# Layer 0's MLP ends with latents, then the context's halves in other banks; layer 1 begins on latents with native branch units

## The edit

The last four units of layer 0's MLP run on the latents' 256 columns; their context halves follow into banks 4, 6, 7 and the first unit's bank, the first before the sum of the latents' norm and three after it. The norm after the MLP, the gated addition, the norm before the mixer and the modulation run on the latents alone. Layer 1's first eight units (g0 a0 g1 a1 c0 h0 c1 h1) run natively on `y`, so the latents need no split before them and these weights none at all; kv kr q0 q1 b0 b1 follow as split products. Between the native units, the context's sums, norm, gated addition and modulation are made, and both streams are split before kv. Some semaphores are merged to make room. The diff, cut to its core:

```diff
-NATIVE = range(U_RGELU, U_RGELU + KT)
+L1_NATIVE = 8
+U_L2B = U_L2 + L2_UNITS
+NATIVE = [*range(U_RGELU, U_RGELU + KT), *range(U_L2B, U_L2B + L1_NATIVE)]
...
+LATE = 4
+LATE_UNITS = [U_L2B - LATE + j for j in range(LATE)]
...
+    def native_block(u, src, k, T):
+        w = raw_ring[:, UNIT_AT[u] % RAW_SLOTS, k * P:(k + 1) * P]
+        return nc.tensor.matmul(bank(u % BANKS, T), w, src[:, k, 0:T], start=(k == 0), stop=(k == KT - 1))
+
+    def native(pe, u, src, T):
+        native_open(pe, u)
+        for k in range(KT):
+            last = native_block(u, src, k, T)
...
+    def first_natives(pe, u, src, T, first):
+
+        for v in range(u, u + FIRST):
+            native_open(pe, v)
+        for k in range(KT):
+            first(k)
+            for v in range(u, u + FIRST):
+                last = native_block(v, src, k, T)
+                if k == KT - 1:
+                    last.then_inc(unit_done, 1)
...
+        with pe.Fori(0, QUARTERS - late) as i:
+            quarter(i, KT)
+        if late:
+            quarter(QUARTERS - 1, KT - LATE)
+            for j in range(LATE):
+                u = LATE_UNITS[j]
+                pe.wait_ge(lo_ready, SPLIT[u] + 1)
+                pe.wait_ge(drained[u % BANKS], u // BANKS)
+                half_unit(u, bank(u % BANKS), LAT).then_inc(unit_done, 1)
+            late_half(pe, 0)
+
+    def half_unit(u, to, c):
+
+        s = SPLIT[u] % SPLIT_SLOTS
+        for k in range(KT):
+            w_hi, w_lo = hi_ring[:, s, k * P:(k + 1) * P], lo_ring[:, s, k * P:(k + 1) * P]
+            nc.tensor.matmul(to[:, c], w_hi, hid_hi[:, k, c], start=(k == 0), stop=False)
+            nc.tensor.matmul(to[:, c], w_hi, hid_lo[:, k, c], start=False, stop=False)
+            last = nc.tensor.matmul(to[:, c], w_lo, hid_hi[:, k, c], start=False, stop=(k == KT - 1))
+        return last
+
+    LATE_BANKS = [4, 6, 7, LATE_UNITS[0] % BANKS]
+
+    def late_half(pe, j):
+
+        if j == 3:
+            wait_drained(pe, LATE_UNITS[0])
+        half_unit(LATE_UNITS[j], bank(LATE_BANKS[j]), CONTEXT).then_inc(flag("late_half"), 1)
+
+    def late_sum_pe(pe, m):
+        for k in range(KT):
+            pe.wait_ge(flag("ctx_squares"), KT * (m + 1) + k + 1)
+            last = nc.tensor.matmul(bank(6, SEQ), ones[:, :], sq[:, k, CONTEXT], start=(k == 0), stop=(k == KT - 1))
+        last.then_inc(flag("ctx_sum"), 1)
+
+    def late_squares_act(act, m, blocks, src):
+        for k in blocks:
+            if m:
+                act.wait_ge(flag("late_updated"), k + 1)
+            elif k >= KT - LATE:
+                act.wait_ge(flag("late_added"), k - (KT - LATE) + 1)
+            else:
+                wait_drained(act, LATE_UNITS[0] - (KT - LATE) + k)
+            nc.scalar.activation(sq[:, k, CONTEXT], src[:, k, CONTEXT], ACT.Square).then_inc(flag("ctx_squares"), 1)
+
+    def late_rstd_act(act, link, m):
+        act.wait_ge(flag("ctx_sum"), m + 2)
+        exp_set()
+        link(nc.scalar.activation(stat[:, CONTEXT], bank(6, SEQ), ACT.Ln, bias=eps[:, 1:2], scale=1.0 / D))
+        exp_set()
+        nc.scalar.activation(rstd[:, CONTEXT], stat[:, CONTEXT], ACT.Exp, scale=-0.5).then_inc(flag("ctx_rstd"), 1)
+
+    def late_scaled_act(act, link):
+        for k in range(KT):
+            act.wait_ge(flag("ctx_normed"), KT + k + 1)
+            link(nc.scalar.activation(y[:, k, CONTEXT], normed[:, k % 2, CONTEXT], ACT.Identity, scale=coef[:, 1, 1, k, 1:2],
+                                      bias=coef[:, 1, 0, k, 1:2]))
+            nc.scalar.activation(x_hi[:, k, CONTEXT], y[:, k, CONTEXT], ACT.Copy).then_inc(split_hi, 1)
+
+    def late_added_dve(dve):
+        for j in range(LATE):
+            k = KT - LATE + j
+            dve.wait_ge(flag("late_half"), j + 1)
+            nc.vector.tensor_tensor(y[:, k, CONTEXT], bank(LATE_BANKS[j])[:, CONTEXT], y[:, k, CONTEXT], ALU.add).then_inc(flag("late_added"), 1)
+
+    def late_gated_dve(dve, link):
+        dve.wait_ge(flag("ctx_rstd"), 2)
+        for k in range(KT):
+            link(nc.vector.tensor_tensor(normed[:, k % 2, CONTEXT], y[:, k, CONTEXT], rstd[:, CONTEXT], ALU.mult))
+            nc.vector.scalar_tensor_tensor(x[:, k, CONTEXT], normed[:, k % 2, CONTEXT], coef[:, 0, 5, k, 1:2], x[:, k, CONTEXT],
+                                           ALU.mult, ALU.add).then_inc(flag("late_updated"), 1)
+
+    def late_scaled_dve(dve, s):
+
+        def lo(k):
+            dve.wait_ge(split_hi, KT * (s + 1) + k + 1)
+            nc.vector.tensor_tensor(x_lo[:, k, CONTEXT], y[:, k, CONTEXT], x_hi[:, k, CONTEXT].bitcast(F32), ALU.subtract).then_inc(x_ready, 1)
+
+        dve.wait_ge(flag("ctx_rstd"), 3)
+        for k in range(KT):
+            nc.vector.tensor_tensor(normed[:, k % 2, CONTEXT], x[:, k, CONTEXT], rstd[:, CONTEXT], ALU.mult).then_inc(flag("ctx_normed"), 1)
+            if k:
+                lo(k - 1)
+        lo(KT - 1)
 
...
+                W = SEQ if u in LATE_UNITS else T
                 wait_unit(dve, u)
-                nc.vector.tensor_tensor(y[:, j, 0:T], bank(u % BANKS, T), y[:, j, 0:T], ALU.add).then_inc(drained[u % BANKS], 1)
+                nc.vector.tensor_tensor(y[:, j, 0:W], bank(u % BANKS, W), y[:, j, 0:W], ALU.add).then_inc(drained[u % BANKS], 1)
...
+    ORDERS = [ORDER, ORDER[0:4] + ORDER[8:12] + ORDER[4:8] + ORDER[12:14]]
+    ABOVE = {5: 8, 6: 9, 7: 10}
+    LATE_SUMS = [2, 5]
+    LATE_ACT = {2: "lat_hi", 3: "rstd", 4: "squares", 6: "scaled"}
+    LATE_DVE = {2: "lat_lo", 3: "gated", 6: "scaled"}
...
-            first_units(pe, L.base, x_hi, x_lo, T, lambda k: pe.wait_ge(x_ready, KT * (L.split + 1) + k + 1))
+            first_natives(pe, L.base, y, T, lambda k: pe.wait_ge(flag("normed_f32"), KT * L.split + k + 1))
         else:
             lat_halves(pe, L.base, lambda k: pe.wait_ge(x_ready, KT * (L.split + 1) + k + 1))
-        for j, name in enumerate(ORDER):
-            if j >= done:
+        for j, name in enumerate(L.order):
+            if j >= done and L.base + j in NATIVE:
+                native(pe, L.base + j, y, T)
+                if j in LATE_SUMS:
+                    late_sum_pe(pe, LATE_SUMS.index(j))
+            elif j >= done:
+                if l and j == L1_NATIVE:
+                    pe.wait_ge(x_ready, KT * (L.split + 2))
                 unit(pe, L.base + j, x_hi, x_lo, L.width(name))
-            if j == KV_SUM:
+            if j == L.kv_sum:
                 if l == 0:
...
+        def late_act(j):
+            step = LATE_ACT.get(j) if l else None
+            if step == "lat_hi":
+                for k in range(KT):
+                    nc.scalar.activation(x_hi[:, k, LAT], y[:, k, LAT], ACT.Copy).then_inc(flag("ctx_hi"), 1)
+            if step == "rstd":
+                late_rstd_act(act, link, 0)
+            if step == "squares":
+                late_squares_act(act, 1, range(KT), x)
+            if step == "scaled":
+                late_rstd_act(act, link, 1)
+                late_scaled_act(act, link)
+
...
-            next_lo(dve, u)
-            if j == KV_SUM + 2:
+            if u not in NATIVE:
+                next_lo(dve, u)
+            elif j in ABOVE:
+                lo_split(dve, L.base + ABOVE[j])
+            step = LATE_DVE.get(j) if l else None
+            if step == "lat_lo":
+                for k in range(KT):
+                    dve.wait_ge(flag("ctx_hi"), KT + k + 1)
+                    nc.vector.tensor_tensor(x_lo[:, k, LAT], y[:, k, LAT], x_hi[:, k, LAT].bitcast(F32), ALU.subtract)
+            if step == "gated":
+                late_gated_dve(dve, link)
+            if step == "scaled":
+                late_scaled_dve(dve, L.split)
...
-                T = TB if L.l else SEQ
-                squares_act(act, L.norm, T, x, "x_updated", L.updated - KT)
-                norm_rstd_act(act, link, L.norm, T, 1)
-                modulated_act(act, L.split, T, L.l, 0, None if L.l else "pre_mix")
+                squares_act(act, L.norm, SEQ, x, "x_updated", L.updated - KT)
+                norm_rstd_act(act, link, L.norm, SEQ, 1)
+                modulated_act(act, L.split, SEQ, L.l, 0, None if L.l else "pre_mix")
+                if L.l:
+                    late_squares_act(act, 0, range(KT - LATE, KT), y)
...
-                gated_dve(dve, link, L.norm + 3, L.T, L.l, 5)
+                gated_dve(dve, link, L.norm + 3, SEQ, L.l, 5)
+                if L.l == 0:
+                    late_added_dve(dve)
...
-                mlp_pe(pe, 2 + L.l, L.base + L2_IN + 3 + KT, L.T, L.split + 2)
-                norm_pe(pe, L.norm + 3, L.T)
+                mlp_pe(pe, 2 + L.l, L.base + L2_IN + 3 + KT, L.T, L.split + 2, late=L.l == 0)
+                norm_pe(pe, L.norm + 3, SEQ)
+                if L.l == 0:
+                    for j in range(1, LATE):
+                        late_half(pe, j)
```

(103 more changed lines are left out.)

36 lines of the change are left out of this document (22 added, 14 removed).

## What the kernel has to compute

```python
for i in range(DEPTH):
    last = i == DEPTH - 1
    ml, mc = modulation(c, w_mod[i], b_mod[i]), modulation(c_ctx[None, :], w_mod[i], b_mod[i])
    hl = modulate(rmsnorm(xl, g_pre_mix[i]), ml[0], ml[1])
    hc = modulate(rmsnorm(xc, g_pre_mix[i]), mc[0], mc[1])
    zl = hl @ w_in[i]
    if last:
        zc_kv = hc @ w_in[i][:, KV_START:ROPE_END]
    else:
        zc = hc @ w_in[i]
        zc_kv = zc[..., KV_START:ROPE_END]
    k_c, v_c = mla_keys_values(zc_kv, g_kv[i], w_kv_b[i], None)
    k_l, v_l = mla_keys_values(zl[..., KV_START:ROPE_END], g_kv[i], w_kv_b[i], rope)
    # attention, a 31-tap conformer branch and a 3-tap short convolution, merged and projected
    y_l = mix_stream(zl, concatenate([k_c, k_l]), concatenate([v_c, v_l]), rope, ...)
    xl_new = xl + ml[2] * rmsnorm(y_l, g_post_mix[i])
    h2 = modulate(rmsnorm(xl_new, g_pre_mlp[i]), ml[3], ml[4])
    a = relu(h2 @ w_mlp_in[i])
    xl_new = xl_new + ml[5] * rmsnorm((a * a) @ w_mlp_out[i], g_post_mlp[i])
    if not last:
        ...   # the same for the context, with mc
    xl = xl_new
return xl
```

## Baseline

| | |
|---|---|
| time, median of 3 | 1805.22 us |
| the profiled execution | 1801.04 us, span 1799.2 us |
| granted TensorE clock, mean | 0.976 |
| PE busy | 1647.6 us (92%) |
| DVE busy | 1190.9 us (66%) |
| ACT busy | 536.0 us (30%) |
| POOL busy | 375.8 us (21%) |

### One profiled run, no edit

The page is one execution under the profiler, slowest core; times in us unless marked ns, Lnnn a source line. Parts: engine busy times, 40 slices in busy tenths (PEclk is TensorE's granted clock), DMA queues, the critical chain, the costliest instruction groups (busy, mean ns, idle before and its releaser), DMA issues.

```text
span 1799.2 us, 26861 instructions
## 1 busy us (share of the span) xinstructions
PE 1647.6 (92%) x10914; PEld 1420.9 (79%) x10914; DVE 1190.9 (66%) x1662; ACT 536.0 (30%) x1062; POOL 375.8 (21%) x308
## 2 busy tenths in 40 slices
PE   7978599999899999999888999999999798889996
PEld 6867489999688999988645578888888475679996
DVE  6653478888866888859764464444444687478886
ACT  4424231111353122143465340101011545641111
POOL 1100124444112444400000111212122000134442
PEclk9989899999999999999999999999999899999998
DMA  7850655565656555542201313233333140235551
GB/s 292 296 202 11 235 188 177 187 187 177 235 186 222 176 176 178 180 168 94 82 1 33 132 59 105 90 97 93 98 92 102 37 151 24 70 93 177 176 175 46
DMA packets 69875, 247.27 MB, mean 137 GB/s; under 512 B 7456, under 2 KB 10528, under 8 KB 69664
## 3 DMA queue, kind: packets, MB, share of 16 engines
q1 hardware_dynamic: 69792, 246.18, 42.5%
HBM read 245.10 MB, written 1.05 MB: 137 GB/s over the span
## 4 chain that ended last, share of the span: by engine, by line
PE 64%; DVE 26%; ACT 8%; issue 2%; DMA 1%; SPq 0%; DVEq 0%; ACTq 0%
PE psum L352 14%; PE psum L354 14%; PE psum L353 14%; DVE lo_ring L317 8%; DVE relu L1158 4%; DVE hid_lo L1159 3%; PE psum L368 3%; PE psum L370 2%; PE psum L369 2%; PE psum L988 2%; DVE x L1121 1%; PE psum L451 1%; DVE normed L1119 1%; DVE c_soft L1807 1%; ACT c_p L1628 1%
## 5 line engine op out<-in xcount | busy, mean ns | idle before, releaser
L1965 POOL TENSOR_SCALAR hi_ring<-raw_ring 128x1024 fp32r<-128x1024 f32 x304 | 375.6, 1238 | 1396.5 <-PE psum L354 935.5
L317 DVE TENSOR_TENSOR lo_ring<-raw_ring,hi_ring 128x1024 fp32r<-128x1024 f32 x356 | 535.5, 1505 | 76.1 <-PE psum L354 30.9
L352 PE MATMUL psum<-x_hi,hi_ring 128*128 128x256 f32 (+1 forms) x1360 | 427.7, 315 | 24.9 <-DVE lo_ring L317 13.0
L353 PE MATMUL psum<-x_lo,hi_ring 128*128 128x256 f32 (+1 forms) x1360 | 422.2, 310 | 0.0
L354 PE MATMUL psum<-x_hi,lo_ring 128*128 128x256 f32 (+1 forms) x1360 | 422.1, 310 | 0.0
L352 PE MATMUL psum<-hid_hi,hi_ring 128*128 128x256 f32 (+1 forms) x1024 | 316.8, 309 | 4.1 <-DVE hid_lo L1159 4.1
L354 PE MATMUL psum<-hid_hi,lo_ring 128*128 128x256 f32 (+1 forms) x1024 | 314.6, 307 | 0.0
L353 PE MATMUL psum<-hid_lo,hi_ring 128*128 128x256 f32 (+1 forms) x1024 | 314.0, 307 | 0.0
L352 PEld LDWEIGHTS psum<-x_hi,hi_ring 128*128 128x128 f32 x1360 | 261.2, 192 | 48.8 <-DVE lo_ring L317 18.2
L353 PEld LDWEIGHTS psum<-x_lo,hi_ring 128*128 128x128 f32 x1360 | 261.4, 192 | 13.4 <-issue 0.2
L354 PEld LDWEIGHTS psum<-x_hi,lo_ring 128*128 128x128 f32 x1360 | 261.3, 192 | 13.1
(11 more groups left out here) (376 smaller groups left out, 1962.5 us busy)
## 6 DMA issues: line engine op xcount, KB each, us to landing
raw_ring<-weights SPq DMA_DIRECT2D x460, 512.0 KB, 3.9
h_const<-hyb_consts SPq DMA_DIRECT2D x1, 1088.0 KB, 11.7
x<-xT SPq DMA_DIRECT2D x1, 1024.0 KB, 5.9
x<-ctxT SPq DMA_DIRECT2D x1, 1024.0 KB, 17.1
outT<-x SPq DMA_DIRECT2D x1, 1024.0 KB, 4.8
shared<-shared_consts SPq DMA_DIRECT2D x1, 398.0 KB, 13.8
par<-params SPq DMA_DIRECT2D x1, 301.5 KB, 6.5
```

The lines of the kernel that those rows point to most:

```text
L317: nc.vector.tensor_tensor(lo_ring[:, s, :], raw_ring[:, UNIT_AT[u] % RAW_SLOTS, :], hi_ring[:, s, :].bitcast(F32), ALU.subtract).then_inc( ...
L352: nc.tensor.matmul(bank(u % BANKS, T), w_hi, hi[:, k, 0:T], start=(k == 0), stop=False)
L353: nc.tensor.matmul(bank(u % BANKS, T), w_hi, lo[:, k, 0:T], start=False, stop=False)
L1965: nc.gpsimd.tensor_scalar(hi_ring[:, n % SPLIT_SLOTS, :], raw_ring[:, slot, :], 1.0, 0.0, ALU.mult, ALU.add).then_inc(hi_ready, 1)
```

## On the chip

About level: a run takes 0.3% less time than it did.

The changed kernel took 1798.87 us, the median of 20 runs (1796.53 to 1807.34), against 1805.65 us before (1797.53 to 1810.51, 20 runs): ratio 0.997, 95% interval 0.9958 to 0.9983. That is a gain of 3 to 8 us. In a later session, with runs of the kernel before beside it, the ratio was 0.9984 (0.9965 to 1.0003). The profiled executions differ by less: spans of 1799.2 and 1797.5 us.

A forecast was written before the change was run, and what follows sets the result against it. No engine was thought full at the layer border, an 85.0 us stretch ended by VectorE's queue at 1478.1 us. Earlier latents, less native units and the context's chain, bring the keys near 1471, 7 us gained: 1798 us, range 1789 to 1807.

The forecast's parts named there:

- the end of the low part of the keys: End of the layer-border stretch: expected near 1471 us instead of 1478, 7 us gained, 0.4% of the time.
- the front: Start of the border: latents' sum 8.3 us earlier at 1384.8, gated addition 7.0 us instead of 12, native pair near 1402.3.
- a split unit: Layer 1's branch units: about 2.75 us split against 3.44 native, 5.5 us added in all.
- a wait of 7 us ahead of kv: TensorE before the key projection: idle about 7 us, from 1436.7 until the context's chain ends at 1444.
- One reading: Kernel before, layer border: TensorE mostly waits from the MLP's end at 1393.1 us until the projections run densely.
- the end of the projections: Layer 1, after the context is ready: TensorE ends at 1469 us and VectorE near 1471.
- The native stretch: Layer 1's eight native units and two context sums: 27.5 + 6.9 us on TensorE from 1402.3, ending at 1436.7.
- the rest behind kv's start: TensorE from 1444 us: two wide and four narrow split units and small sums, 24.4 us, to 1469.
- VectorE's list: VectorE's work through the projections: seven low parts, 28 taps and key work behind the modulation, ending near 1471 us.
- the last modulation: Context's chain before kv: 8 x (0.61 + 0.42) = 8.2 us on ScalarE after a sum, put at 1435 to 1444.
- The case in which the kernel ends slower: Context's steps between branch work delay kv to 1458 us instead of 1444, keys near 1485, total 1812; slower given 0.10.

## Afterwards

### Why the prediction was right in the total and wrong in its middle

- **The total.** 1798 us with a range of 1789 to 1807 was forecast, and most likely a change within 0.5%; measured were 1798.87 us and a ratio of 0.997 (0.9958 to 0.9983). The agreement of the totals is luck: the forecast gained all 7 us by the end of the low part of the keys, where the trace shows 0.6 us, and the rest came from behind the keys and, probably, from the granted clock, neither of which the forecast had.
- **The main cause of the small gain.** What the front gains, the projections give back, because they now wait for the context. The latents' norms start earlier and on half the columns, so layer 1's first projection is read 21.0 us earlier (56.6 instead of 77.6 us after a common point A in layer 0's MLP). But the key projection kv needs the context, whose norm, addition and modulation now stand after the latents', between branch units; kv is read 10.5 us later than before (100.2 against 89.7), and the last projection only 1.8 us earlier (118.0 against 119.8). The front's part and the wait's were each tried. With layer 0's MLP at full width again the kernel took 1803.49 us, level with or slightly slower than before (ratio 1.002, 1.0 to 1.0039). With seven of eight blocks of the context's modulation left out, TensorE's wait ahead of kv fell from 7.0 to 0.6 us, kv was read 8.7 us earlier and the kernel took 1790.62 us (ratio 0.9936, 0.9907 to 0.9966).
- **Where the 19 us went**, from rows: a native unit takes 16 records of about 0.217 us, 3.47 us, against 24 x 0.12 = 2.88 split, 3.5 us for the six that follow the reading of the first (the first two run as a pair ahead of it); the context's two sums, 2 x 3.47 = 6.9 us; the wait, 7.0 us; half of the 4.9 us of matmuls at half clock behind it, 2.4 us. Together 19.8 us, against 21.0 - 1.8 = 19.2 missing. (The prediction took 2.75 us for a split unit and so 5.5 for all eight native ones; by the measured 2.88 it is 4.7.) The native units' share was not tried by itself. The Trainium skill, "FP8 and Floating Point Precision", section "TensorE Precision Notes", says that true FP32 takes four passes through the array; the trace agrees, roughly, as 0.43 us for a native block of 256 columns is 3.6 times the 0.12 us of one split matmul.
- **Right: the front.** The prediction put the first sum at 1384.8 us, the first native pair near 1402.3 and a wait of 7 us ahead of kv. Measured were 1386.4, 1404.0 and 7.0 us, 1.2 us of each start being drift from ahead of the change. The wait has its forecast length only because both its ends came late alike: it ran from 1440.5 to 1447.5 us instead of 1436.7 to 1444. One reading was wrong without a term resting on it: that TensorE mostly waited before, from the MLP's end until the projections run densely. From 1396 to 1432 us it was busy 23.1 of 36 us, at a mean clock of 0.86.
- **Wrong step: the end of the projections.** The prediction let kv start near 1444 us, TensorE end at 1469 and VectorE at 1471. Measured: 1447.5, 1473.7 and 1478.7. Three terms were too small. The native stretch ended at 1440.4 instead of 1436.7, 1.2 us of it drift and 1.7 us TensorE at half clock from 1404.6 to 1408.1. Then the clock fell at the wait: from 1445.6 to 1452.4 the granted clock was 0.50, 1.2 GHz instead of 2.4, after 5.1 us without a matmul. The prediction had no term for it: the rest behind kv's start was put at 24.4 us and took 26.2, of which 2.4 are the half clock. With matmuls on constants put into the wait the clock stayed at 1.00 and the low part of the keys came 2.2 us earlier. And VectorE's list was summed as work, while it waits in order: it stood 1.35 us until ScalarE had rounded a weight, behind q1, before it could scale the keys at 1470.85; then copies, taps and another low part kept it until 1478.1, though ScalarE had the keys' high part by 1475.7. This last term was read from the trace and not tried by itself.
- **Wrong: why the context came late.** The prediction priced the last modulation (8.2 us; measured 8.1 from 1439.4 to 1447.5) and put its start at 1435 without following the queues. Its sum ended at 1433.6; ScalarE then waited for unit c1 to 1437.1, and VectorE finished taps and low parts at 1439.0. With the step one unit earlier in both lists, and no work less, the kernel took 1793.69 us beside 1801.16 us for the changed one on the same chip, and the trace reached the end of the keys' low part 3.5 us earlier; about 3 us of the 7.5 between the medians are left when executions of equal mean clock are compared.
- **Not foreseen: a gain behind the keys.** From the end of the low part of the keys to layer 1's MLP the trace of after is 2.3 us shorter (119.1 against 121.4 us). Of that, 1.6 us are gained by the first maximum of the scores (1478.72 to 1502.52 against 1478.11 to 1503.46): the query norm, moved out of VectorE's loop, left room for four more taps ahead of the keys, and four taps of 0.4 us each are missing from the chain behind them. The other 0.7 us lie where the granted clock differs: from 1500 to 1560 us it was 0.97 after and 0.91 before, from 1560 to 1600 it was 0.87 after and 0.91 before. In all, from A to layer 1's MLP, 2.9 us are gained. Measured from a second execution of before it is 6.6 us; the two traces of before are alike up to that first maximum, and behind it their clocks differ. So the traces show 2.2 us of shorter path, and of the median's 6.8 us the rest is probably granted clock; that is not shown outright, as the clocks of the first session's executions of before are not on record. When both kernels were measured again the medians were 2.4 us apart (ratio 0.9984, 0.9965 to 1.0003). Why the attention's clock was higher in both traces of after (0.97 from 1500 to 1560 us) stays open.

The case in which the kernel ends slower (the context's chain in order between branch work, kv at 1458 us and 1812 us in all) named the right mechanism at four times its size (14 us late instead of 3.5).

### What to carry to other kernels

When one stream is moved ahead of another, follow the consumer that needs both: its start, not the first matmul's, sets the gain. Walk the late stream's chain through each engine's list with the releases of the neighbouring items, since a step placed one item too late waited here for a product that it does not use. And fill or avoid TensorE's wait, as it is paid a second time in the clock behind it.

### What the runs showed of the hardware

- The half clock after a wait cost 2.2 us behind 7.0 us of waiting, and went when the wait was filled with 6.9 us of idle work. Behind a wait of 4.2 us the clock was at 0.50 for 3.2 us; behind one of 0.6 us it stayed at 1.00. The Trainium skill, "TensorE: Matmul & The Clock Gate", Part 1, says that the throttled state is the default and that activity releases it; the trace agrees, with 0.50 from 1445.6 us, after 5.1 us without a matmul, and 1.00 again from 1452.4, with matmuls running since 1447.5.
- Executions of one kernel on one chip differed by up to 16.7 us, mostly with their mean granted clock. On one chip the kernel before took from 1796.9 us at 0.975 to 1808.2 us at 0.965, about 1.1 us for each 0.001; on another, from 1798.9 us at 0.974 to 1815.6 us at 0.962. Two of its traces agree to 0.1 us up to the first maximum of the scores and then differ by 3.7 us, where these windows (PE, PEld, DVE, ACT, POOL busy, clock) differ. First trace of before:

```profile
1500.00:1560.00 60.00, 45.77 (x243) 30.09 (x242) 36.66 (x78) 33.81 (x72) 0.00 (x0) 0.91 0.00 1
1560.00:1600.00 40.00, 33.48 (x216) 29.22 (x215) 22.07 (x34) 21.06 (x45) 8.42 (x5) 0.91 0.34 106
```

The second:

```profile
1500.00:1560.00 60.00, 45.55 (x230) 29.88 (x229) 35.06 (x75) 32.61 (x70) 0.00 (x0) 0.86 0.00 1
1560.00:1600.00 40.00, 33.08 (x207) 28.93 (x206) 21.56 (x35) 21.86 (x45) 8.08 (x4) 0.88 0.35 106
```

The first trace of the changed kernel and, behind the dots, the second's first window:

```profile
1500.00:1560.00 60.00, 46.68 (x269) 31.87 (x268) 37.53 (x77) 36.46 (x77) 0.00 (x0) 0.97 0.04 10
1560.00:1600.00 40.00, 33.46 (x206) 29.40 (x205) 21.81 (x35) 19.44 (x41) 10.12 (x6) 0.87 0.30 91
...
1500.00:1560.00 60.00, 46.67 (x279) 32.75 (x278) 36.69 (x74) 37.75 (x79) 0.00 (x0) 0.97 0.06 17
```

A gain of 3 us in this kernel is smaller than what the clock does to single executions, so medians of few runs do not show it. Traces compared from a common point do, up to where their clocks part.
